# Seven-product gate and up projections: weight sums by accumulating transfers and on VectorE, and the root applied after the down projection

### Which function is being tuned?

```python
xn = rmsnorm(x, g_ffn)
x = x + (jax.nn.silu(xn @ w_gate) * (xn @ w_up)) @ w_down
```

### What does the change do?

S1 is now loaded and summed by transfers: A21 goes straight into a buffer of two (`base`), and a transfer issued by GpSimd adds A22 to it. VectorE forms S2 and S3 (`add_up`), and a second accumulating transfer adds A12 to the buffer of S2, once both parts of S2 have been taken, which makes S4. GpSimd's own arithmetic is gone. The weights come in five parts in place of four: (p1, p2), (p5, p6), p7, p3, p4. The combined results have two buffers, and the end of a pair (`corner`, `low_row`, the low parts of the hidden tiles) is placed behind p1 of the next pair, ahead of that pair's part 1. The factor `rstd` is applied to the gate alone ahead of the hidden tile, and the second factor is applied behind the down projection, in two operations for each tile before the addition to the residual. Two tiles of the down projection are interleaved at the start of each chunk's down stage. The diff, cut to its core:

```diff
-        for m in ms:
-            for kind in ("gate", "up"):
-                q = pair(kind, m)
-                end = m == ms[-1] and kind == "up"
-                head = q == start
-                steps.extend([("prod", (q, 0)), ("part", (q, 2))])
-                if m == ms[0] and kind == "gate":
-                    steps.append(("part", (q, 3)))
-                steps.extend([("prod", (q, 1)), ("prod", (q, 2))])
-                if head:
-                    steps.extend([("norm_sum", 2), ("norm", 2)])
-                steps.extend([] if end else [("part", (q + 1, 0))])
-                steps.extend([("prod", (q, 3)), ("post", (q, 0)), ("first", q) if end else ("part", (q + 1, 1)), ("prod", (q, 4))])
-                steps.extend([] if end else [("part", (q + 1, 3))])
-                if kind == "up":
-                    steps.append(("gated", q - 1))
-                if not end:
-                    steps.append(("sum", (q + 1, 1)))
-                if not end and (m != ms[-1]):
-                    steps.append(("sum", (q + 2, 0)))
-                steps.extend([("prod", (q, 5)), ("prod", (q, 6)), ("post", (q, 1))])
...
+        for q in qs:
+            n = q + 1
+            rows = [("corner", q - 1), ("low_row", q - 1)] if q > first else []
+            behind = [("hid_lo", q - 1)] if q > first else []
+            if q == start:
+                steps.extend([("prod", (q, "p1")), ("prod", (q, "p5")), ("part", (q, 2)), ("prod", (q, "p2")), ("prod", (q, "p6")),
+                              ("norm_sum", 2), ("norm", 2), ("add_first", q)])
+            else:
+                ahead_1 = [("part", (q, 1))] if q > first else []
+                steps.extend([("prod", (q, "p1")), *rows, *ahead_1, ("part", (q, 2)), ("prod", (q, "p2")), ("prod", (q, "p6")), *behind,
+                              ("add_first", q), ("prod", (q, "p5"))])
+            steps.extend([("part", (q, 3)), *([("part", (n, 0))] if q < last else [("hi", d0), ("lo", d0)]), ("part", (q, 4)),
+                          ("prod", (q, "p7")), ("add_second", q), *([("sum", n)] if q < last else [("hi", d1), ("lo", d1)]),
+                          ("prod", (q, "p3")), ("high_row", q), ("prod", (q, "p4"))])
+        steps.extend([("corner", last), ("low_row", last), ("hid_lo", last), ("unit", (d0, 0, nk - 2)), ("unit", (d1, 0, nk - 2)),
+                      ("unit", (d0, nk - 2, nk)), ("unit", (d1, nk - 2, nk))])
...
+                    def base(q):
+                        first = pairs[q][3]
+                        if q < 2 or pairs[q - 2][0] != l:
+                            tile_full(sp, l, "co", 0)
+                        if q >= 2:
+                            split_in(sp, ("part", (q - 2, 1)))
+                        load(sums[:, s1_at(q)], weight_half(first + 1, 0), base_in[q % 2])
...
-                        if part in (0, 3):
+                        u = pairs[q][3] + (part == 4)
+                        if part in (0, 4):
                             act.wait_ge(raw_in[u % RAW], 16 * (u // RAW + 1))
+                        elif part == 3:
+                            act.wait_ge(s4_in, 16 * (q + 1))
                         else:
-                            act.wait_ge(summed, 4 * q + 2 * part)
+                            if part == 1:
+                                act.wait_ge(s1_in[q % 2], 16 * (q // 2 + 1))
+                            act.wait_ge(summed, 2 * q + part)
                         if PLAN.slot_wait["part", (q, part)]:
                             act.wait_ge(unit_done, PLAN.slot_wait["part", (q, part)])
                         af(hi, src, ACT.Copy).then_inc(split_hi, 1)
...
+                    def copy_out(q):
+
+                        product_full(act, q, "p1")
+                        if q >= 2:
+                            act.wait_ge(high_in, q - 1)
+                        af(ev[:, q % 2, 1, :], psum[:, P_BANK["p1"], 0:HALF], ACT.Copy).then_inc(copied, 1)
+
+                    def finish_row(q, low):
+
+                        _, name, m, _ = pairs[q]
+                        k = (m + low) % HID
+                        if name == "gate":
+                            act.wait_ge(S.g_in, m + 1 + low)
+                            af(gated[:, low, :], gated[:, low, :], ACT.Silu).then_inc(S.g_act_s, 1)
+                        else:
+                            act.wait_ge(S.hid_in, m + 1 + low)
+                            af(halves(hid_hi[:, k, :]), row_of(low), ACT.Copy).then_inc(S.hid_hi_s, 1)
...
+                    def add_up(q):
+
+                        first = pairs[q][3]
+                        dve.wait_ge(s1_in[q % 2], 16 * (q // 2 + 1))
+                        if q:
+                            split_in(dve, ("part", (q - 1, 3)))
+                        for u in (first, first + 1):
+                            dve.wait_ge(raw_in[u % RAW], 16 * (u // RAW + 1))
+                        a11, a21 = raw[:, first % RAW, 0:KH, :], raw[:, (first + 1) % RAW, 0:KH, :]
+                        v.tensor_tensor(sums[:, 1], a11, sums[:, s1_at(q)], ALU.subtract).then_inc(summed, 1)
+                        v.tensor_tensor(s3[:], a11, a21, ALU.subtract).then_inc(summed, 1)
...
+                    def corner(q):
+
+                        product_full(dve, q, "p4")
+                        dve.wait_ge(second_in, q + 1)
+                        v.tensor_tensor(ev[:, q % 2, 3, :], psum[:, P_BANK["p4"], 0:HALF], ev[:, q % 2, 2, :], ALU.add).then_inc(corner_in, 1)
+
+                    def consume(q, low):
+
                         _, name, m, _ = pairs[q]
-                        for i in range(2):
-                            dve.wait_ge(combined, base + 3 + i)
-                            x = tile_of_pair(i)
-                            if name == "gate":
-                                if m:
-                                    dve.wait_ge(S.hid_in, m)
-                                v.tensor_tensor(halves(gated[:, i, :]), x, halves(rstd[:]), ALU.mult).then_inc(S.g_in, 1)
-                            else:
-                                dve.wait_ge(S.gated_s, m + i + 1)
-                                v.tensor_tensor(x, x, halves(gated[:, i, :]), ALU.mult).then_inc(S.hid_in, 1)
+                        x, g = row_of(low, q), halves(gated[:, low, :])
+                        if name == "gate":
+                            if m:
+                                dve.wait_ge(S.hid_in, m)
+                            v.tensor_tensor(g, x, halves(rstd[:]), ALU.mult).then_inc(S.g_in, 1)
+                        else:
+                            dve.wait_ge(S.g_act_s, m + 1 + low)
+                            v.tensor_tensor(x, x, g, ALU.mult).then_inc(S.hid_in, 1)
+
+                    def low_row(q):
+
+                        dve.wait_ge(corner_in, q + 1)
+                        consume(q, 1)
+
+                    def high_row(q):
+
+                        e = ev[:, q % 2]
+                        m = pairs[q][2]
+                        if q % 2 == 0 and m and m % HID == 0:
+                            dve.wait_ge(S.x_added, KT * (m // HID))
+                        product_full(dve, q, "p3")
+                        dve.wait_ge(second_in, q + 1)
+                        v.tensor_tensor(e[:, 4:6, :], psum[:, 3:5, 0:HALF], both(e[:, 1:2, :]), ALU.add).then_inc(high_in, 1)
+                        dve.wait_ge(high_in, q + 1)
+                        consume(q, 0)
...
+                        elif kind in DOWN:
+                            before = KT * DOWN.index(kind) + j
+                            if before:
+                                dve.wait_ge(S.x_added, before)
+                            for h, (a, b) in enumerate(HALVES):
+                                last = v.tensor_tensor(ev[:, 0, 4 + h, :], proj[s][h][:, 0:HALF], rstd[:, a:b], ALU.mult)
+                                last.then_inc(slot_free[s], 1)
+                            tile_read(dve, l, kind, j)
+                            v.tensor_tensor(halves(xT[:, j, :]), halves(xT[:, j, :]), ev[:, 0, 4:6, :], ALU.add).then_inc(S.x_added, 1)
...
-                        if kind == "sum":
-                            q, second = j
-                            u = pairs[q][3]
-                            a1, a2 = raw[:, u % RAW], raw[:, (u + 1) % RAW]
-                            if q == 0 or pairs[q - 1][0] != l:
-                                tile_full(pool, l, "co", 0)
-                            if q:
-                                split_in(pool, ("part", (q - 1, 1 + second)))
-                            pool.wait_ge(raw_in[(u + 1) % RAW], 16 * ((u + 1) // RAW + 1))
-                            pool.wait_ge(raw_in[u % RAW], 16 * (u // RAW + 1))
-                            if second:
-                                nc.gpsimd.tensor_tensor(sums[:, 2], a1[:, 0:KH, :], a2[:, 0:KH, :], ALU.subtract).then_inc(summed, 1)
-                                pool.wait_ge(summed, 4 * q + 2)
```

(164 more changed lines are left out.)

71 lines of the change are left out of this document (27 added, 44 removed).

### Where does the old version spend its time?

One profiled execution on the slowest core, in us unless ns is written; L12 is line 12 of the kernel. 1 busy time (PEld: TensorE's weight loads), 2 busy tenths in 40 slices (PEclk: granted clock), 3 DMA queues, 4 the chain that ended last, 5 costly groups with the idle time before them and its releaser, 6 DMA issues.

```text
span 1829.1 us, 33788 instructions
## 1 busy us (share of the span) xinstructions
PE 1733.0 (95%) x13832; PEld 1643.5 (90%) x13832; DVE 1188.5 (65%) x2252; ACT 690.5 (38%) x1206; POOL 390.9 (21%) x242
## 2 busy tenths in 40 slices
PE   7999999999988999999999999999999899989996
PEld 7899889988888998998999988899878889989986
DVE  5675775544588658648666566745448784794774
ACT  4312454434463324333432133533345442332332
POOL 0100000000147156246010000000002561661540
PEclk9999999999999999999999999999999999999998
DMA  5322234224122232232332122342322222323231
GB/s 207 98 59 74 77 95 138 82 86 129 47 81 90 84 86 89 93 92 93 104 121 69 60 74 83 106 131 76 96 93 70 81 93 93 93 72 102 82 98 68
DMA packets 52497, 167.35 MB, mean 91 GB/s; under 512 B 6904, under 2 KB 9976, under 8 KB 51960
## 3 DMA queue, kind: packets, MB, share of 16 engines
q1 hardware_dynamic: 52344, 165.18, 28.9%
HBM read 153.97 MB, written 11.15 MB: 90 GB/s over the span
## 4 chain that ended last, share of the span: by engine, by line
PE 68%; DVE 17%; issue 8%; ACT 6%; DMA 0%; SPq 0%; ACTq 0%; DVEq 0%
PE psum L964 14%; PE psum L966 14%; PE psum L967 14%; PE psum L1004 4%; DVE w_lo L1510 4%; PE psum L1006 4%; PE psum L1005 4%; DVE a_lo L1510 3%; ACT w_hi L1271 3%; PE psum L1198 2%; PE psum L1214 2%; PE psum L1185 1%; DVE w_lo L1504 1%; DVE ev L1524 1%; PE psum L954 1%
## 5 line engine op out<-in xcount | busy, mean ns | idle before, releaser
L966 PE MATMUL psum<-xn_lo,w_hi 128*128 128x272 f32 x1376 | 372.1, 289 | 0.0
L967 PE MATMUL psum<-xn_hi,w_hi 128*128 128x272 f32 x1376 | 371.4, 289 | 0.0
L964 PE MATMUL psum<-xn_hi,w_lo 128*128 128x272 f32 x1376 | 295.4, 296 | 17.1 <-DVE w_lo L1478 10.6
L1969 POOL TENSOR_TENSOR sums<-raw 128x512 f32<-128x512 f32 x44 | 71.0, 1613 | 1057.5 <-DMA raw<-in_weights 980.6
L966 PEld LDWEIGHTS psum<-xn_lo,w_hi 128*128 128x128 f32 x1376 | 260.6, 189 | 0.0
L967 PEld LDWEIGHTS psum<-xn_hi,w_hi 128*128 128x128 f32 x1376 | 260.0, 189 | 0.0
L1004 PE MATMUL psum<-b_hi,w_lo 128*128 128x272 f32 x704 | 210.1, 298 | 44.0 <-DVE a_lo L1510 29.4
L1504 DVE TENSOR_TENSOR w_lo<-raw,w_hi 128x1024 fp32r<-128x1024 f32 (+1 forms) x181 | 219.5, 1214 | 37.9 <-ACT w_hi L1260 36.8
L964 PEld LDWEIGHTS psum<-xn_hi,w_lo 128*128 128x128 f32 x1376 | 215.9, 190 | 23.8 <-DVE w_lo L1478 10.6
L1260 ACT ACTIVATE w_hi<-raw 128x1024 fp32r<-128x1024 f32 (+1 forms) x181 | 185.3, 1032 | 128.0 <-PE psum L967 124.5
L1006 PE MATMUL psum<-b_hi,w_hi 128*128 128x272 f32 x704 | 204.8, 291 | 0.0
(11 more groups left out here) (334 smaller groups left out, 3830.5 us busy)
## 6 DMA issues: line engine op xcount, KB each, us to landing
raw<-in_weights SPq DMA_DIRECT2D x270, 512.0 KB, 3.7
out_k_fm<-kh SPq DMA_DIRECT2D x8, 272.0 KB, 2.5
out_y_fm<-y SPq DMA_DIRECT2D x8, 272.0 KB, 2.3
bias<-in_bias SPq DMA_DIRECT2D x2, 1024.0 KB, 5.7
out_p_att_v<-vtok_a SPq DMA_DIRECT2D x8, 256.0 KB, 2.0
out_mk_fm<-mkT SPq DMA_DIRECT2D x8, 256.0 KB, 4.2
xkT<-in_mem_kT SPq DMA_DIRECT2D x8, 256.0 KB, 3.3
xv<-in_mem_v SPq DMA_DIRECT2D x8, 256.0 KB, 4.1
```

What stands on the lines that cost most here:

```text
L964: mm(pb[h][:, 0:HALF], wl, xh[:, a:b], start=first, stop=False)
L966: mm(pb[h][:, 0:HALF], wh, xl[:, a:b], start=False, stop=False)
L967: last = mm(pb[h][:, 0:HALF], wh, xh[:, a:b], start=False, stop=final)
L1969: nc.gpsimd.tensor_tensor(sums[:, 0], a2[:, 0:KH, :], a2[:, KH:KT, :], ALU.add).then_inc(summed, 1)
```

### How long did it take before?

| what | value |
|---|---|
| median of three runs | 1827.73 us |
| the profiled execution, its span | 1830.89 us, 1829.1 us |
| busy: TensorE, VectorE, ScalarE, GpSimd | 1733.0, 1188.5, 690.5, 390.9 us |
| granted TensorE clock, mean of the span | 0.99 |
| TensorE idle ahead of the b_hi by w_lo matmuls of the products | 44.0 us |
| VectorE, low part of two summed blocks (128x1024), mean | 1593 ns |
| VectorE, low part of A22 (128x512), mean | 1479 ns |
| ScalarE, high part of 128x1024, of 128x512 | 1.05 us, 0.62 us |
| ScalarE, one row tile (128x544), copy of p1 (128x272) | 0.66 us, 0.38 us |
| VectorE, one PSUM tile added (128x272) | 429 ns |
| GpSimd, each of the four weight sums, median | 1.29 to 2.27 us |

### Did it help?

The kernel now needs 6.9% more time.

The changed kernel takes 1957.45 us (1954.27 to 1958.77) where the kernel before, timed beside it, takes 1829.3: a ratio of 1.0695, with a 95% interval of 1.0672 to 1.0718. It is 128 us slower. Slower was forecast, but 1885 us, with 1945 as the upper end.

The account below looks back on a forecast made before the run. The prediction took a ring through all engines to bound a pair: 11 us plus a landing of about 3, put at 13.9 us instead of 12.3; 38 pairs lose about 60 us, giving 1885 us, between 1812 and 1945.

Parts of the forecast that it names:

- The ring: Path through all engines from one pair's low part of part 1 to the next: 11 us with semaphores, plus S4's landing.
- the landing L: Time for S4's accumulating transfer to land beside a weight load, after part 1's low part: about 3 us, an estimate.
- 38 pairs at 1.6 us: Pairs inside the chunks take 13.9 us instead of 12.3, losing 1.6 us each, about 60 us in all.
- freeing VectorE from GpSimd's sums: In each pair about 1.5 us of VectorE time goes, but two sums of about 0.65 us each arrive.
- The factor behind the down projection: In the down stage, adds VectorE work where it has slack, busy 31 of 67 us; no cost given.

### Why the prediction had the direction right and the size wrong

**The main cause.** The change is slower because its list of steps splits part 1 of a pair (the sums S1 and S2, for p5 and p6) only behind p1 and the low row, inside the pair that needs it, and hangs the S4 transfer behind that. With that one step moved into the pair before, right behind the sums, and all else as in the change, the kernel took 1848.24 us instead of 1957.45; with the S4 transfer also started from the sums, in a buffer of its own, 1824.58 us, against 1828.95 us for the kernel before. With the S4 transfer alone moved, started from the sums, and part 1 left where the change puts it, the kernel took 1891.61 us, which gives back 66 us against 109.

**The ring was right.** The prediction followed one path through all engines, from the low part of part 1 over the S4 transfer, ScalarE and VectorE to the next part 1, and put it at 11 us plus the landing L. The trace has 10.7 plus 4.6, 15.28 us in all. (Its sum is rounded: 11 and 3 make 14 us and not 13.9, and 38 pairs at 1.6 us would give 1888 us and not 1885; both are small beside what follows.) That freeing VectorE from GpSimd's sums would not decide was right too: the low part of A22 fell from 1.48 us on average to 0.69 and VectorE's busy time stayed at 1195 us (1188 before); the new sums, 88 of 0.68 us, take 60 us.

**The term that failed: L, "about 3, an estimate".** It was taken from the plain transfers of 256 and 512 KB, which land in 2.0 and 3.7 us. The 2.0 us belong to an output that is written; the loads of 256 KB on the same page land in more:

```profile
xkT<-in_mem_kT SPq DMA_DIRECT2D x8, 256.0 KB, 3.3
xv<-in_mem_v SPq DMA_DIRECT2D x8, 256.0 KB, 4.1
```

The accumulating transfer of 256 KB needs a median of 4.4 us from issue to landing, and in one turn of the ring, 0.28 us from VectorE to its issue and 4.3 from there to ScalarE's start, it held the ring for 4.6 us. With the plain load of A21 and the S1 transfer issued later the median was 3.9 us and the kernel took 1942.35 us, so 0.5 us is contention; in a turn of the changed kernel in which nothing else moved, 4.0 us passed from the issue to ScalarE's start. Most of the time is the transfer's own. Whether the adding or the issue by GpSimd makes it long was not separated: no run has a plain transfer that GpSimd issues, and the plain loads of 256 KB of weights that SyncE issues land in 2.7 us in the changed kernel. L was 1.6 us too small in 32 steps: about 50 us of the 72 that the forecast of 1885 missed. The Trainium skill, page "DMA: Bandwidth & Descriptors", section "Anatomy of one DMA — SWDGE (gpsimd) path", gives a transfer that GpSimd issues about 2.0 us and the bytes at 436 GB/s, which makes 2.6 us for 256 KB, an estimate; the trace's 4.4 us for one that also adds is longer, and decides.

**What the sum left out.** First, the crossings. The forecast counted 38 equal pairs; the step from a chunk's last pair over the down stage grew by 6.5 us each in four crossings, 26 us, while the first pairs of the chunks, six of the 38, gave back 10.7 us. With part 1 split a pair ahead 2.0 us of the 6.5 were left. Second, a shorter path that lies right behind the long one: p1, its copy, the low row, the high and the low part of part 1, then p6, while TensorE has only p2 to do. It was hidden as long as the landing was the longer. With S4 in a buffer of its own (1891.61 us) or added on VectorE (1888.43 us), and the order as in the change, a pair still took 13.6 and 13.3 us, TensorE waiting 2.0 and 1.7 us for part 1 ahead of p6.

**The clock is a cost of that order, not a cause beside it.** In the kernel with S4 on VectorE, TensorE came out of the same wait of 1.73 us once at a granted clock of 1.00 and once at 0.50, and in the second case a matmul started every 0.226 us instead of 0.126 for 3.2 us: pairs of 12.57 and 14.10 us. The mean clock was 0.973 with the change, 0.972 and 0.973 with S4 in its own buffer and with S4 on VectorE, and 0.991 as soon as part 1 was split ahead (0.990 before the change). What decides which waits are followed by the low level was not shown.

**What does not explain the loss.** The factor behind the down projection: the down stage starts a matmul every 0.127 us, 0.126 before. The transfers' traffic and VectorE's sums: all of them, and the factor, are in the kernel that took 1824.58 us. That they cost nothing is not shown. That kernel misses the 1785 to 1815 us expected of it: S4 lands 6.0 us after its issue beside the weight loads, ScalarE waits 1 to 2 us for it, and TensorE 0.6 us for its low part in a pair; and its four crossings are still 1.4 us each longer than before the change, for a reason that no run separates.

### What carries over to other kernels?

Follow one turn of the ring of buffers and engines, and price each hop from the row of that very operation: a transfer that GpSimd issues and that adds is not a plain one, here 4.4 us against 2.7 for as many bytes. Where there is no such row yet, as in the kernel before, the band has to be as wide as the rows that come near it, here 2.0 to 4.2 us for 256 KB. Where an operand's preparation is placed behind a product of the same stage, in a list that every engine walks in order, that product is all that covers it; one step moved a stage ahead was worth 109 us here. And a wait that is taken away shows the next one: two costs on nearby paths do not add (66 and 109 us when removed alone, 133 together).

### What was not expected of the hardware?

An accumulating transfer of 256 KB, issued by GpSimd, landed 3.5 to 4.0 us after issue at best in the five kernels that have one into S4, and a median of 6.0 us when two weight loads of 512 KB had been issued ahead of it; the issue itself kept GpSimd 0.86 us. A wait of TensorE of 1.7 us could be followed by some 3.2 us at half its clock, which cost nearly as much again (1.5 us) as the wait.
